# An encoder block on one core: a head cut into halves, q before v in the order of projections, and the first square on two engines

## The chip, the core and the metric

The kernel runs on one core of a Trainium2 chip. A core has five engines that work in parallel, each through its own instruction stream in order: TensorE (PE; its weight loads are shown as PEld), VectorE (DVE), ScalarE (ACT), GpSimd (POOL) and SyncE (SP), which here only issues DMA transfers. They meet in semaphores: an instruction waits until a count is reached. The metric is the device time in microseconds, the median over runs.

## The reference

One layer of a streaming encoder over 512 tokens of width 1024, in float32:

```
u = rmsnorm(h, g_pre_mix)                    # mean over the row of u*u, then rsqrt
proj = u @ w_in                              # qa ka va qb kb vb qc kc vc
ya = diff_attention(qa, ka, va, ...)         # 4 heads x 2 maps, blocks of 128 queries
yb = sliding_window_sink_attention(qb, kb, vb, ...)   # 8 heads, 2 shared k/v
yc = chunk_band_attention(qc, kc, vc, ...)   # 8 heads
gates = sigmoid(u @ w_gate + b_gate)         # three gates
h = h + rmsnorm((gates * projections of ya, yb, yc) @ w_out, g_post_mix)
h = h + rmsnorm(conv_ffn(rmsnorm(h, g_pre_ffn)), g_post_ffn)
```

## The kernel before, in words

Every engine's program is written out by hand; there is no scheduler. To keep float32 precision, each operand is split in a high part (float32r) and a low part, and a product takes three matmuls, hi*hi, hi*lo and lo*hi (`triple`, L2299 to L2301, on the attention's projections). One such triple over one of eight blocks of 128 inputs is called a **step**; a projection tile (128 output columns for all 512 tokens) is eight steps.

**The head.** SyncE loads the four token tiles (128 tokens each) and the first weight tiles into a ring of four. ScalarE squares a token tile with the sum over the row (`square`, L1028), GpSimd turns the sum into 1/r.m.s. (`rstd`, L869 and L872), VectorE scales the tile (L1587 for the first, L1570), TensorE transposes it (L2338 for the first tile, L2318), ScalarE copies the high half out of PSUM (L1042, L1044, L1032) and VectorE makes the low half (L1594, L1576). The square of the third token tile is VectorE's (L1597). A weight tile is split by ScalarE (high, L1018) and GpSimd (low, L862). Before the transposes of the first tile TensorE spreads the gain over the partitions by matmul (L2332) and does transposes of an identity that serve nothing but to keep it running (L2326). Then come the products of the first two value tiles, token tile by token tile (`value_products`, L2484).

**The attention** goes through 12 units (4 of branch A, 4 of C, 4 of B) of four query tiles each: 48 **slots**, numbered 0 to 47. In a slot TensorE does some projection steps, the product of the last slot's probabilities with v (`pv`), the scores of the next slot (`qk`, L2382 and L2383), and the transposes of this slot's probabilities (`turn_probs`, L2474). VectorE adds the bias and takes the row's extremum (L1771), makes low halves of the last probabilities (L1687), and later normalises; ScalarE takes the exponential. The table `GEMM_ORDER` gives the order of the projection tiles, with the unit in the name (`q3` is the query tile of unit 3), and `SLOT_CUTS` how many steps each slot of a unit does, as cumulated counts; slot -1 stands for what is done before the first scores.

A projection tile goes to one of two PSUM banks in turn, so a tile may start only when the tile two places before it in the order has left its bank:

```
kind = TILES[g - 2][0]
pe.wait_ge(proj_act, g - 1)                                   # copied by ScalarE
if kind in "qk":
    pe.wait_ge(proj_lo, QK_TILES.index(g - 2) + 1)            # split by VectorE
```

ScalarE copies a finished tile at the end of its own slot (`proj_out`, L1065 for q, L1074 for k). VectorE makes the low half of a q tile at the end of the slot in which the tile ends (L1660); that of a k tile (L1666, L1672 for the last) it makes one slot later, after that slot's softmax input (L1771) and the low halves of the last probabilities (L1687). The first scores of a unit wait for both. What comes after the attention (mixing of the branches, output projection, feed-forward with fewer, combined products) is not touched.

Of the kernel before, what the change touches and what calls it, by code (L numbers as in the profile page):

```python
# [23 lines left out]
ALU = mybir.AluOpType  # L24
# [4 lines left out]
P = 128  # L29
SEQ, D = 512, 1024  # L30
CHUNK = 64
KT = D // P
# [6 lines left out]
RING = 4  # L39


GEMM_ORDER = ("va0 vb0 q0 k0 q1 k1 v2 q2 k2 v3 q3 k3 v4 q4 k4 v5 q5 k5 v6 q6 k6 v7 q7 k7 v8 k8 q8 "
              "gate0 q9 gate1 gate2 q10 gate3 gate4 q11 gate5 gate6 gate7")
SLOT_CUTS = ((0, 5, 11, 17, 23),) + 3 * ((0, 5, 11, 17, 24),) + 4 * ((0, 5, 10, 17, 24),) + (
    (0, 6, 11, 17, 23), (0, 5, 11, 16, 22), (0, 5, 11, 16, 22), (0, 3, 7, 10, 14))
SPLIT_AHEAD = RING + 2
WARM_UP = (11, 4, 1)

LO_PIECES = 4
# [77 lines left out]
def attention_gemms():  # L127


    tiles = []  # L130
    for word in GEMM_ORDER.split():
        kind = word.rstrip("0123456789")
        tiles.append((kind, int(word[len(kind):])))
    flat = [(g, k) for g in range(len(tiles)) for k in range(KT)]
    steps, at = {-1: flat[:RING * KT]}, RING * KT
    for u, cuts in enumerate(SLOT_CUTS):
        for qt in range(TT):
            steps[4 * u + qt] = flat[at + cuts[qt]:at + cuts[qt + 1]]
        at += cuts[TT]
    finish = {t: s for s, st in steps.items() for t, k in st if k == KT - 1}  # L140
    return tiles, steps, finish
# [24 lines left out]
def build_encoder(nc, x, w_in, lambda_q1, lambda_k1, lambda_q2, lambda_k2, subln_g, t5_table, sinks,  # L166
# [16 lines left out]
    with ExitStack() as ctx:  # L183
# [273 lines left out]


        x_loaded = [sem(f"x_loaded{t}") for t in range(TT)]
        small_loaded = [sem(f"small_loaded{i}") for i in range(7)]  # L460
        raw_loaded = [sem(f"raw_loaded{r}") for r in range(RING)]
        bias_loaded = [sem(f"bias_loaded{r}") for r in range(4)]
        dist_stored = sem("dist_stored")
# [3 lines left out]
        stored = sem("stored")  # L467
        w_hi_done = sem("w_hi_done")
        w_lo_done = sem("w_lo_done")
        xs_first = sem("xs_first")  # L470
        first_turned = sem("first_turned")
        u_first_hi = sem("u_first_hi")
# [156 lines left out]
        def _(sp):  # L629
# [4 lines left out]
            load_x(1)  # L634

            def load_small():
                sp.dma_start(t5_in, t5_table).then_inc(small_loaded[0], 16)
                sp.dma_start(crel_in, c_rel_table[0].rearrange("(a p) h -> p a h", p=64)).then_inc(small_loaded[1], 16)
                sp.dma_start(conv_in[:, 0:3, :], conv_w[0].rearrange("c (j n) -> j c n", n=P)).then_inc(small_loaded[3], 16)
                sp.dma_start(conv_in[:, 3, :], conv_b[0].rearrange("(j n) -> j n", n=P)).then_inc(small_loaded[3], 16)  # L640
                sp.dma_start(bgate_in, b_gate[0].rearrange("(j n) -> j n", n=P)).then_inc(small_loaded[3], 16)
                for i, v in enumerate((lambda_q1, lambda_k1, lambda_q2, lambda_k2)):
                    sp.dma_start(lam_in[:, i, :], v[0].partition_broadcast(P)).then_inc(small_loaded[4], 16)
                sp.dma_start(sink[:], sinks[0].partition_broadcast(P)).then_inc(small_loaded[6], 16)
                sp.dma_start(sub_raw[:], subln_g[0].rearrange("(n a) -> n a", a=1)).then_inc(small_loaded[5], 16)

            def load(t, r, dst, src):

# [12 lines left out]
            def by_k_wide(t, r, src):  # L661

                dst = raw[:, r, :].rearrange("p (k n) -> p k n", n=2 * P)
                load(t, r, (dst[:, 0:2, :], dst[:, 2:4, :]), (src[:, 0:2, :], src[:, 2:4, :]))

            def by_row(t, r, src):

# [181 lines left out]
        def _(pool):  # L849
# [15 lines left out]
            def rstd(n, t):  # L865

                c = norm_count(n, t)
                pool.wait_ge(squares, c)
                pool.tensor_scalar(norm_ms[:, n, t:t + 1], norm_ss[:, n, t:t + 1], 1.0 / D, EPS,  # L869
                                   ALU.mult, ALU.add).then_inc(mean_done, 1)  # L870
                pool.wait_ge(mean_done, c)
                pool.tensor_tensor(norm_rstd[:, n, t:t + 1], norm_ms[:, n, t:t + 1], minus_half[:, 0:1],  # L872
                                   ALU.pow).then_inc(rstd_done, 1)
# [13 lines left out]

            rstd(0, 0)
            rstd(0, 1)
            w_lo(0, 0)  # L890
            pool.wait_ge(w_hi_done, 2)
            w_lo_quarter(1, 0)
            rstd(0, 2)
# [120 lines left out]
        def _(act):  # L1014
# [19 lines left out]

            act.dma_start(g_row, g_pre_mix).then_inc(small_loaded[2], 16)
            act.wait_ge(x_loaded[0], 16)
            square(0, 0, x_tok[:, 0, :])
            act.wait_ge(x_loaded[1], 16)
            square(0, 1, x_tok[:, 1, :])
            w_hi_at(0)  # L1040
            act.wait_ge(first_turned, 1)
            act.copy(u_hi[:, 0:4, 0:P], turned_tokens(0, 0)[:, 0:4, :]).then_inc(u_first_hi, 1)  # L1042
            act.wait_ge(xs_turned, 1)
            act.copy(u_hi[:, 4:8, 0:P], turned_tokens(0, 0)[:, 4:8, :]).then_inc(u_hi_done, 1)  # L1044
            w_hi_at(1)
# [518 lines left out]
        def _(dve):  # L1564
# [15 lines left out]
            dve.memset(ones_rows, 1.0).then_inc(ones_set, 1)  # L1580
            dve.memset(pages[CHUNK:P, QK_PG + 2:QK_PG + 8:5, :].bitcast(F32), 0.0).then_inc(q_lo_cleared, 1)
            dve.memset(pages[0:CHUNK, Q_LO_PG:Q_LO_PG + 2, :].bitcast(F32), 0.0).then_inc(q_lo_cleared, 1)
            dve.wait_ge(rstd_done, 1)
            for part in range(2):
                c = slice(512 * part, 512 * (part + 1))
# [5 lines left out]
            for part in range(2):  # L1591
# [2 lines left out]
                dve.tensor_tensor(u_lo[:, ks, 0:P], turned_tokens(0, 0)[:, ks, :], u_hi[:, ks, 0:P].bitcast(F32), sub)\  # L1594
                   .then_inc(u_lo_done if part else u_first_lo, 1)
            dve.wait_ge(x_loaded[2], 16)
            dve.tensor_tensor_reduce(tmp, x_tok[:, 2, :], x_tok[:, 2, :], 1.0, 0.0, ALU.mult, ALU.add,  # L1597
                                     norm_ss[:, 0, 2:3]).then_inc(squares, 1)
            u_low(1, 0)
# [5 lines left out]
            def tables():  # L1605
# [21 lines left out]
                dve.tensor_tensor(lam_dif[:], lam_exp[:, 1:2], lam_exp[:, 0:1], sub).then_inc(lam_done, 1)  # L1627
                dve.wait_ge(lam_done, 1)
                dve.tensor_scalar(neg_lam[:], lam_dif[:], -LAM_INIT, None, ALU.add).then_inc(lam_done, 1)
                dve.wait_ge(small_loaded[5], 16)  # L1630
                dve.tensor_scalar(sub_col[:], sub_raw[:], 1.0 - LAM_INIT, None, ALU.mult).then_inc(lam_done, 1)
                dve.wait_ge(small_loaded[6], 16)
                dve.tensor_scalar(neg_sink[:], sink[:], -1.0, None, ALU.mult).then_inc(lam_done, 1)
                dve.wait_ge(lam_done, 4)
                dve.wait_ge(mask_done, 1)
# [660 lines left out]
        def _(pe):  # L2296
# [5 lines left out]

            def turn_tables():

                for i, loads in ((0, 1), (1, 1), (3, 3)):
                    pe.wait_ge(small_loaded[i], 16 * loads)
                pe.transpose(psum[0:12, O_BANK, 0:32], t5_in, ident[0:32, 0:32])
                for c in range(4):
                    pe.transpose(psum[:, O_BANK, 32 + 44 * c:76 + 44 * c], conv_in[:, c, :], ident[0:44, 0:44])
                pe.transpose(psum[:, O_BANK, 208:232], bgate_in, ident[0:24, 0:24])  # L2310
                for a in range(5):
                    last = pe.transpose(psum[0:8, O_BANK + 1, 64 * a:64 * a + 64], crel_in[:, a, :], ident[0:64, 0:64])
                last.then_inc(tables_turned, 1)
# [174 lines left out]
                return mm  # L2488

            first, second, both = range(4), range(4, KT), range(KT)  # L2490
            pe.wait_ge(u_first_hi, 1)
            pe.wait_ge(w_hi_done, 1)
            value_products(0, u_hi, whi, first)
            turn_tokens(1, 0, x_tok[:, 1, :])
            pe.wait_ge(u_first_lo, 1)
            value_products(0, u_lo, whi, first)
# [408 lines left out]
```

## Time and profile before

| what | value |
|---|---|
| median of 3 runs | 847.74 us (846.5 to 848.87) |
| the profiled execution, its time | 847.32 us |
| its span, first to last instruction | 845.5 us |
| TensorE busy | 833.3 us, 99% of the span |
| VectorE busy | 651.2 us, 77% |
| ScalarE busy | 478.9 us, 57% |
| GpSimd busy | 399.9 us, 47% |
| mean granted TensorE clock | 0.996 of full speed |

The times of all rows are counted from the start of the span. The span lies inside the device time; 1.8 us of the profiled execution lie around it. The granted clock is a share of 2.4 GHz, so 0.50 is 1.2 GHz.

### The profile page before, as it was taken

What the parts mean: (1) busy time and instruction counts of PE and PEld (TensorE: products, weight loads), DVE (VectorE), ACT (ScalarE), POOL (GpSimd) and SP (SyncE); (2) the same over time, 40 slices, a digit from 0 to 9 for tenths busy, and PEclk for the clock granted to TensorE, in tenths of its full rate; (3) what the DMA queues carried; (4) which work ended last, traced back from release to release, by engine and by line L of the source; (5) the groups of instructions that cost most, each with busy time, mean ns of one, the idle gap of its engine ahead of it and who ended that gap; (6) DMA issues with size and microseconds to landing.
All of it is one profiled execution on the core that took longest, in us unless ns stands there. A gap on an engine that the chain in (4) does not pass through costs nothing.

```text
span 845.5 us, 13419 instructions
## 1 busy us (share of the span) xinstructions
PE 833.3 (99%) x4701; PEld 728.2 (86%) x4701; DVE 651.2 (77%) x1261; ACT 478.9 (57%) x904; POOL 399.9 (47%) x511
## 2 busy tenths in 40 slices
PE   8899999999999999999999999999999999999997
PEld 7788888888888888999998889899999999988885
DVE  6567777888876777975544279988888888999995
ACT  5456656777766754544444446455565656555662
POOL 6454434424443437887667434766565656010002
PEclk9999999999999999999999999999999999999999
DMA  7621233232223213333334741555553434396584
GB/s 232 178 75 53 73 99 99 74 99 81 68 74 79 64 52 98 89 113 113 116 109 166 224 158 49 170 168 171 167 175 114 131 110 137 130 325 216 176 290 153
DMA packets 138055, 111.35 MB, mean 132 GB/s; under 512 B 7591, under 2 KB 121199, under 8 KB 136708
## 3 DMA queue, kind: packets, MB, share of 16 engines
q1 hardware_dynamic: 136362, 102.05, 39.5%
q0 software_dynamic: 720, 5.24, 1.7%
q10 hardware_dynamic: 906, 3.20, 1.0%
q8 instruction: 38, 0.62, 0.3%
q14 instruction: 29, 0.24, 0.1%
HBM read 97.05 MB, written 13.42 MB: 131 GB/s over the span
## 4 chain that ended last, share of the span: by engine, by line
PE 96%; DVE 2%; DMA 1%; ACT 1%; POOL 0%; issue 0%; SPq 0%; DVEq 0%
PE banks L2299 24%; PE banks L2301 24%; PE banks L2300 24%; PE banks L2598 3%; PE banks L2599 3%; PE banks L2600 3%; PE banks L2474 2%; PE banks L2382 2%; PE banks L2383 2%; PE banks L2769 1%; PE banks L2768 1%; PE banks L2767 1%; PE banks L2446 1%; PE banks L2484 1%; PE banks L2453 1%; DMA ring_raw<-in_w_in_dram 1%
## 5 line engine op out<-in xcount | busy, mean ns | idle before, releaser
L862 POOL TENSOR_TENSOR ring_lo<-ring_raw,ring_hi 128x256 fp32r<-128x256 f32 x380 | 311.2, 851 | 283.4 <-ACT ring_hi L1018 283.1
L2299 PE MATMUL banks<-u_hi,ring_hi 128*128 128x512 f32 (+1 forms) x580 | 222.7, 384 | 0.0
L2301 PE MATMUL banks<-u_hi,ring_lo 128*128 128x512 f32 (+1 forms) x580 | 217.9, 376 | 0.0
L2300 PE MATMUL banks<-u_lo,ring_hi 128*128 128x512 f32 (+1 forms) x580 | 217.6, 375 | 0.0
L2301 PEld LDWEIGHTS banks<-u_hi,ring_lo 128*128 128x128 f32 x580 | 109.4, 189 | 20.2
L2300 PEld LDWEIGHTS banks<-u_lo,ring_hi 128*128 128x128 f32 x580 | 109.9, 189 | 18.1
L2299 PEld LDWEIGHTS banks<-u_hi,ring_hi 128*128 128x128 f32 x580 | 109.7, 189 | 17.9
L1018 ACT CAST ring_hi<-ring_raw 128x1024 fp32r<-128x1024 f32 x96 | 100.2, 1044 | 40.0 <-PE banks L2301 23.6
L2120 DVE SCALAR_TENSOR_TENSOR wide<-banks,cols,wide 128x511 f32<-128x511 f32 x88 | 64.6, 744 | 3.5 <-ACT wide L1381 1.6
L2299 PE MATMUL banks<-pages,ring_hi 128*128 128x512 f32 (+1 forms) x180 | 61.2, 340 | 0.0
L2300 PE MATMUL banks<-pages,ring_hi 128*128 128x512 f32 (+1 forms) x180 | 61.2, 340 | 0.0
L2301 PE MATMUL banks<-pages,ring_lo 128*128 128x512 f32 (+1 forms) x180 | 61.1, 340 | 0.0
L1170 ACT ACTIVATE scratch<-scratch,negmax 128x193 f32<-128x193 f32 (+5 forms) x96 | 49.5, 517 | 10.6 <-DVE negmax L1771 10.0
L869 POOL TENSOR_SCALAR norm_ms<-norm_ss 128x1 f32<-128x1 f32 x15 | 4.5, 302 | 99.1 <-ACT pages L1028 98.8
L2299 PE MATMUL banks<-ring_hi,pages 128*128 128x512 f32 x112 | 44.0, 393 | 0.0
L2301 PE MATMUL banks<-ring_hi,pages 128*128 128x512 f32 x112 | 43.6, 390 | 0.0
L2300 PE MATMUL banks<-ring_lo,pages 128*128 128x512 f32 x112 | 43.6, 389 | 0.0
L1381 ACT ACTIVATE wide<-banks,cols 128x512 f32<-128x512 f32 x40 | 31.0, 775 | 21.1 <-DVE banks L2094 13.4
L944 POOL TENSOR_TENSOR ring_lo<-ring_raw,ring_hi 128x256 fp32r<-128x256 f32 x44 | 37.2, 864 | 11.7 <-ACT ring_hi L1409 11.7
L1771 DVE CUSTOM_DVE_ANT_0 scratch<-banks,scratch 128x128 f32<-128x128 f32 (+3 forms) x64 | 28.9, 486 | 14.8 <-PE banks L2474 13.8
L1118 ACT CAST pages<-banks 128x256 fp32r<-128x256 f32 (+5 forms) x32 | 17.9, 561 | 35.9 <-PE banks L2474 35.5
L2301 PEld LDWEIGHTS banks<-pages,ring_lo 128*128 128x128 f32 x180 | 34.2, 190 | 3.8
(334 smaller groups left out, 2021.0 us busy)
## 6 DMA issues: line engine op xcount, KB each, us to landing
ring_raw<-in_w_ffn_up_dram SPq DMA_DIRECT2D x88, 256.0 KB, 3.5
ring_raw<-in_w_in_dram SPq DMA_DIRECT2D x60, 256.0 KB, 3.4
ring_raw<-in_w_ffn_down_dram SPq DMA_DIRECT2D x55, 256.0 KB, 3.7
ring_raw<-in_w_gate_dram SPq DMA_DIRECT2D x48, 256.0 KB, 3.3
split_tokens<-pages SPq DMA_DIRECT2D x5, 1024.0 KB, 6.8
pages<-split_tokens POOLq DMA_DIRECT2D x5, 1024.0 KB, 5.8
ring_raw<-in_w_out_dram SPq DMA_DIRECT2D x16, 256.0 KB, 3.1
second_tokens<-wide SPq DMA_DIRECT2D x10, 384.0 KB, 4.0
```

Source lines behind the costliest of these rows:

```text
L862: last = pool.tensor_tensor(wlo[:, r, c], raw[:, r, c], whi[:, r, c].bitcast(F32), ALU.subtract)
L944: last = pool.tensor_tensor(dst[:, c], src[:, c], hi[:, c].bitcast(F32), ALU.subtract)
L1018: act.copy(whi[:, r, :], raw[:, r, :]).then_inc(w_hi_done, 1)
L1170: act.activation(p_out, p_in, ACT.Exp, scale=-1.0, bias=negmax[:, s % 2, m:m + 1], accum_out=rowsum[:, s % 2, m:m + 1]).then_inc(exp_done, 1)
L1381: act.activation(wide[:, 4 + 2 * j + c, :], psum[:, 2 * j + c, :], ACT.Identity, scale=cols[:, 88 + fc:89 + fc], bias=cols[:, 132 + fc:133 ...
L1771: dve.tensor_tensor_reduce(scratch[:, P_PAGE + m, c0:c0 + n], psum[:, SC_BANK + m, 0:n], scratch[:, BIAS_PAGE + b % 4, j0:j0 + n], -1.0, c ...
L2120: dve.scalar_tensor_tensor(out=y[:, back:SEQ], in0=psum[:, 2 * j + c, 0:SEQ - back], scalar=tap, in1=y[:, back:SEQ], op0=ALU.mult, op1=ALU ...
L2299: pe.matmul(out, lhs_hi, rhs_hi, start=start, stop=False)
L2300: pe.matmul(out, lhs_hi, rhs_lo, start=False, stop=False)
L2301: return pe.matmul(out, lhs_lo, rhs_hi, start=False, stop=stop)
L2598: pe.matmul(dst, w_h, u_h, start=False, stop=False, skip_group_check=True)
L2599: pe.matmul(dst, w_h, u_l, start=False, stop=False, skip_group_check=True)
```

## The change

In the head, the first weight tile's load is cut in three DMAs, its first half has a semaphore of its own, and ScalarE, GpSimd and TensorE take that half first. The square of the first token tile is done by ScalarE on columns 0 to 511 and by VectorE on columns 512 to 1023; VectorE's result already holds 1/D and EPS, and GpSimd's first mean adds it. In the order of the projections, q comes before v in every unit from 2 on, and k8 after v8. The first five steps of q1 move ahead of the first scores, and the last four units get other counts. The loads of small tables get fewer semaphores.

```diff
-GEMM_ORDER = ("va0 vb0 q0 k0 q1 k1 v2 q2 k2 v3 q3 k3 v4 q4 k4 v5 q5 k5 v6 q6 k6 v7 q7 k7 v8 k8 q8 "
+GEMM_ORDER = ("va0 vb0 q0 k0 q1 k1 q2 v2 k2 q3 v3 k3 q4 v4 k4 q5 v5 k5 q6 v6 k6 q7 v7 k7 q8 v8 k8 "
               "gate0 q9 gate1 gate2 q10 gate3 gate4 q11 gate5 gate6 gate7")
 SLOT_CUTS = ((0, 5, 11, 17, 23),) + 3 * ((0, 5, 11, 17, 24),) + 4 * ((0, 5, 10, 17, 24),) + (
-    (0, 6, 11, 17, 23), (0, 5, 11, 16, 22), (0, 5, 11, 16, 22), (0, 3, 7, 10, 14))
+    (0, 5, 10, 15, 20), (0, 5, 10, 15, 20), (0, 5, 10, 15, 20), (0, 4, 8, 12, 16))
+STEPS_AHEAD = 5
...
-    steps, at = {-1: flat[:RING * KT]}, RING * KT
+    at = RING * KT + STEPS_AHEAD
+    steps = {-1: flat[:at]}
...
-                load(t, r, (dst[:, 0:2, :], dst[:, 2:4, :]), (src[:, 0:2, :], src[:, 2:4, :]))
+                if t == 0:
+                    sp.dma_start(dst[:, 0:2, :], src[:, 0:2, :]).then_inc(first_raw, 16)
+                    load(t, r, (dst[:, 2, :], dst[:, 3, :]), (src[:, 2, :], src[:, 3, :]))
+                else:
+                    load(t, r, (dst[:, 0:2, :], dst[:, 2:4, :]), (src[:, 0:2, :], src[:, 2:4, :]))
...
                 pool.wait_ge(squares, c)
-                pool.tensor_scalar(norm_ms[:, n, t:t + 1], norm_ss[:, n, t:t + 1], 1.0 / D, EPS,
+                rest = EPS
+                if c == 1:
+                    pool.wait_ge(first_square, 1)
+                    rest = norm_ms[:, n, t:t + 1]
+                pool.tensor_scalar(norm_ms[:, n, t:t + 1], norm_ss[:, n, t:t + 1], 1.0 / D, rest,
...
-            w_lo(0, 0)
+            pool.wait_ge(first_half_hi, 1)
+            w_lo_quarter(0, 0)
+            w_lo_quarter(0, 1)
+            pool.wait_ge(w_hi_done, 1)
+            w_lo_quarter(0, 2)
+            w_lo_quarter(0, 3).then_inc(w_lo_done, 1)
...
-            square(0, 0, x_tok[:, 0, :])
+            square(0, 0, x_tok[:, 0, 0:512], 512)
             act.wait_ge(x_loaded[1], 16)
             square(0, 1, x_tok[:, 1, :])
-            w_hi_at(0)
+            act.wait_ge(first_raw, 16)
+            act.copy(whi[:, 0, 0:512], raw[:, 0, 0:512]).then_inc(first_half_hi, 1)
             act.wait_ge(first_turned, 1)
             act.copy(u_hi[:, 0:4, 0:P], turned_tokens(0, 0)[:, 0:4, :]).then_inc(u_first_hi, 1)
+            act.wait_ge(raw_loaded[0], 32)
+            act.copy(whi[:, 0, 512:1024], raw[:, 0, 512:1024]).then_inc(w_hi_done, 1)
...
+            dve.wait_ge(x_loaded[0], 16)
+            dve.tensor_tensor_reduce(tmp[:, 0:512], x_tok[:, 0, 512:1024], x_tok[:, 0, 512:1024], 1.0 / D, EPS,
+                                     ALU.mult, ALU.add, norm_ms[:, 0, 0:1]).then_inc(first_square, 1)
             dve.wait_ge(rstd_done, 1)
...
-                for i, loads in ((0, 1), (1, 1), (3, 3)):
-                    pe.wait_ge(small_loaded[i], 16 * loads)
+                pe.wait_ge(small_loaded[3], 5 * 16)
...
+            pe.wait_ge(first_half_hi, 1)
             pe.wait_ge(u_first_hi, 1)
+            value_products(0, u_hi, whi, range(2))
             pe.wait_ge(w_hi_done, 1)
-            value_products(0, u_hi, whi, first)
+            value_products(0, u_hi, whi, range(2, 4))
```

The added lines shift the numbers: L2299 to L2301 become L2324 to L2326, L2382 becomes L2406, L2474 becomes L2498, VectorE's split of k L1666 becomes L1691.

On TensorE, after the last step of k0, before the change:

```order
L2299 MATMUL banks<-u_hi,ring_hi 128x512
L2300 MATMUL banks<-u_lo,ring_hi 128x512
L2301 MATMUL banks<-u_hi,ring_lo 128x512
L2382 MATMUL banks<-pages 128x128 [waits proj_lo,q_lo_cleared]
L2383 MATMUL banks<-pages 128x128
```

and at the same place of the changed kernel, from the last step of k0 on:

```order
L2324 MATMUL banks<-u_hi,ring_hi 128x512
L2325 MATMUL banks<-u_lo,ring_hi 128x512
L2326 MATMUL banks<-u_hi,ring_lo 128x512
L2324 MATMUL banks<-u_hi,ring_hi 128x512 [waits v_lo,proj_lo,proj_act,w_lo_done]
L2325 MATMUL banks<-u_lo,ring_hi 128x512
```

The first step of q1, with its waits, now stands where the first scores stood; four more steps follow it, and then the scores (L2406) with the wait they had.

On TensorE, the beginning of slot 7 (the rows ahead are the scores of slot 7 and the transposes of slot 6), before the change:

```order
L2383 MATMUL banks<-pages 128x512
L2474 MATMUL banks<-ident,scratch 128x128 [waits probs_lo,probs_ready]
L2474 MATMUL banks<-ident,scratch 128x128 x2
L2299 MATMUL banks<-u_hi,ring_hi 128x512 [waits proj_lo,proj_act,w_lo_done]
L2300 MATMUL banks<-u_lo,ring_hi 128x512
```

and of the changed kernel:

```order
L2407 MATMUL banks<-pages 128x512
L2498 MATMUL banks<-ident,scratch 128x128 [waits probs_lo,probs_ready]
L2498 MATMUL banks<-ident,scratch 128x128 x2
L2324 MATMUL banks<-u_hi,ring_hi 128x512
L2325 MATMUL banks<-u_lo,ring_hi 128x512
L2326 MATMUL banks<-u_hi,ring_lo 128x512
L2324 MATMUL banks<-u_hi,ring_hi 128x512
L2325 MATMUL banks<-u_lo,ring_hi 128x512
L2326 MATMUL banks<-u_hi,ring_lo 128x512
L2324 MATMUL banks<-u_hi,ring_hi 128x512
L2325 MATMUL banks<-u_lo,ring_hi 128x512
L2326 MATMUL banks<-u_hi,ring_lo 128x512
```

Before, v3 starts the slot and its wait for VectorE is for q2 (ended in slot 5). Now the slot begins with the last three steps of q3, and the row behind these is `L2324 MATMUL banks<-u_hi,ring_hi 128x512 [waits proj_lo,proj_act,w_lo_done]`: v3, whose wait is for k2 (ended in the first step of slot 6). VectorE's rows of that slot keep their order. The same pair of places is in slots 11, 15, 19, 23 and 27, one unit on each time, and in slot 31 with q9 and k8.

On ScalarE, the head, before the change (`ring_hi` and `ring_raw` are the weight ring, `pages,norm_ss` the square with its sum):

```order
L1028 ACTIVATE pages,norm_ss<-scratch 128x1024 [waits x_loaded0]
L1028 ACTIVATE pages,norm_ss<-scratch 128x1024 [waits x_loaded1]
L1018 CAST ring_hi<-ring_raw 128x1024 [waits raw_loaded0]
L1042 CAST u_hi<-banks 128x4x128 [waits first_turned]
L1044 CAST u_hi<-banks 128x4x128 [waits xs_turned]
```

and of the changed kernel:

```order
L1046 ACTIVATE pages,norm_ss<-scratch 128x512 [waits x_loaded0]
L1046 ACTIVATE pages,norm_ss<-scratch 128x1024 [waits x_loaded1]
L1059 CAST ring_hi<-ring_raw 128x512 [waits first_raw]
L1061 CAST u_hi<-banks 128x4x128 [waits first_turned]
L1063 CAST ring_hi<-ring_raw 128x512 [waits raw_loaded0]
L1065 CAST u_hi<-banks 128x4x128 [waits xs_turned]
```

The copy of the transposed tokens (`first_turned`) now stands behind half of the weight tile instead of the whole.

## Rows read from the trace of the kernel before

**Rows 1.** The page, its first line and its first part (busy us, share, instructions).

```profile
span 845.5 us, 13419 instructions
...
PE 833.3 (99%) x4701; PEld 728.2 (86%) x4701; DVE 651.2 (77%) x1261; ACT 478.9 (57%) x904; POOL 399.9 (47%) x511
```

**Rows 2.** Who waited for whom, TensorE alone: total us, times, longest.

```profile
PE banks L2382 <- DVE pages L1666: 2.8, 1, 2.8
...
PE banks L2484 <- ACT u_hi L1042: 1.3, 1, 1.3
```

**Rows 3.** The timeline from 37.2 to 44.4 us: start, duration, engine, line, operands, [idle before].

```profile
37.26 0.39 PE L2301 MATMUL banks<-u_hi,ring_lo 128*128 128x512 f32 x1
...
37.69 1.17 ACT L1074 CAST pages<-banks 64x512 fp32r<-64x512 f32 x2 [3.02 <-PE banks L2301]
...
38.89 1.39 DVE L1666 TENSOR_TENSOR pages<-banks,pages 64x512 fp32r<-64x512 f32 x2 [3.49 <-ACT pages L1074]
...
40.43 0.30 PE L2382 MATMUL banks<-pages 128*128 128x128 f32 x1 [2.78 <-DVE pages L1666]
...
41.12 0.73 PE L2299 MATMUL banks<-u_hi,ring_hi 128*128 128x512 f32 x1
...
44.15 0.39 PE L2300 MATMUL banks<-u_lo,ring_hi 128*128 128x512 f32 x1
```

**Rows 4.** Two stretches of TensorE: length, busy us, granted clock, DMA share, GB/s.

```profile
8.00:10.00 2.00, 0.71 (x6) 1.00 1.07 423
...
41.00:42.00 1.00, 1.00 (x4) 0.50 1.02 244
```

**Rows 5.** The timeline of slot 7 (unit 1, fourth query tile).

```profile
79.51 0.49 PE L2474 MATMUL banks<-ident,scratch 128*128 128x128 f32 x3
...
79.75 0.48 PE L2299 MATMUL banks<-u_hi,ring_hi 128*128 128x512 f32 x1
...
80.03 0.69 DVE L1771 CUSTOM_DVE_ANT_0 scratch<-banks,scratch 128x512 f32<-128x512 f32 x1 [0.26 <-PE banks L2474]
...
81.53 0.56 DVE L1687 TENSOR_TENSOR pages<-banks,pages 128x384 fp32r<-128x384 f32 x1 [0.19 <-ACT pages L1118]
...
81.92 0.39 PE L2299 MATMUL banks<-u_hi,ring_hi 128*128 128x512 f32 x1
...
82.12 1.39 DVE L1666 TENSOR_TENSOR pages<-banks,pages 64x512 fp32r<-64x512 f32 x2
```

**Rows 6.** The timeline of slot 19 (unit 4, fourth query tile).

```profile
150.27 0.48 PE L2299 MATMUL banks<-u_hi,ring_hi 128*128 128x512 f32 x1
...
151.78 0.95 DVE L1687 TENSOR_TENSOR pages<-banks,pages 128x768 fp32r<-128x768 f32 x1
...
152.43 0.39 PE L2299 MATMUL banks<-u_hi,ring_hi 128*128 128x512 f32 x1
...
152.76 1.39 DVE L1666 TENSOR_TENSOR pages<-banks,pages 64x512 fp32r<-64x512 f32 x2
```

**Rows 7.** The timeline of the head, 4 to 20 us.

```profile
7.40 0.66 PE L2338 MATMUL banks<-ident,scratch 128*128 128x128 f32 x4
...
9.41 0.58 ACT L1042 CAST u_hi<-banks 128x512 fp32r<-128x512 f32 x1
...
10.04 0.74 PE L2484 MATMUL banks<-ring_hi,u_hi 128*128 128x256 f32 x4 [1.33 <-ACT u_hi L1042]
...
11.22 1.55 DVE L1597 CUSTOM_DVE_ANT_0 wide<-scratch 128x1024 f32<-128x1024 f32 x1
...
12.74 1.23 DVE L1576 TENSOR_TENSOR u_lo<-banks,u_hi 128x1024 fp32r<-128x1024 f32 x1
...
14.96 1.12 PE L2484 MATMUL banks<-ring_hi,u_lo 128*128 128x256 f32 x8
```

**Rows 8.** The timeline in slot 46, 299.5 to 301 us.

```profile
299.69 0.39 PE L2301 MATMUL banks<-u_hi,ring_lo 128*128 128x512 f32 x1
...
300.24 0.74 PE L2453 MATMUL banks<-pages 128*128 128x256 f32 x4 [0.16 <-DVE pages L1692]
```

More of the change, by code:

```diff
@@ L459, in build_encoder @@
         x_loaded = [sem(f"x_loaded{t}") for t in range(TT)]
-        small_loaded = [sem(f"small_loaded{i}") for i in range(7)]
+        small_loaded = [sem(f"small_loaded{i}") for i in range(5)]
         raw_loaded = [sem(f"raw_loaded{r}") for r in range(RING)]
@@ L469, in build_encoder @@
         w_lo_done = sem("w_lo_done")
+        first_raw = sem("first_raw")
+        first_square = sem("first_square")
+        first_half_hi = sem("first_half_hi")
         xs_first = sem("xs_first")
@@ L636, in load_small @@
             def load_small():
-                sp.dma_start(t5_in, t5_table).then_inc(small_loaded[0], 16)
-                sp.dma_start(crel_in, c_rel_table[0].rearrange("(a p) h -> p a h", p=64)).then_inc(small_loaded[1], 16)
+                sp.dma_start(t5_in, t5_table).then_inc(small_loaded[3], 16)
+                sp.dma_start(crel_in, c_rel_table[0].rearrange("(a p) h -> p a h", p=64)).then_inc(small_loaded[3], 16)
                 sp.dma_start(conv_in[:, 0:3, :], conv_w[0].rearrange("c (j n) -> j c n", n=P)).then_inc(small_loaded[3], 16)
@@ L643, in load_small @@
                     sp.dma_start(lam_in[:, i, :], v[0].partition_broadcast(P)).then_inc(small_loaded[4], 16)
-                sp.dma_start(sink[:], sinks[0].partition_broadcast(P)).then_inc(small_loaded[6], 16)
-                sp.dma_start(sub_raw[:], subln_g[0].rearrange("(n a) -> n a", a=1)).then_inc(small_loaded[5], 16)
+                sp.dma_start(sink[:], sinks[0].partition_broadcast(P)).then_inc(small_loaded[1], 16)
+                sp.dma_start(sub_raw[:], subln_g[0].rearrange("(n a) -> n a", a=1)).then_inc(small_loaded[0], 16)
             def load(t, r, dst, src):
@@ L1596, in _ @@
             dve.wait_ge(x_loaded[2], 16)
+            dve.wait_ge(first_square, 1)
             dve.tensor_tensor_reduce(tmp, x_tok[:, 2, :], x_tok[:, 2, :], 1.0, 0.0, ALU.mult, ALU.add,
@@ L1629, in tables @@
                 dve.tensor_scalar(neg_lam[:], lam_dif[:], -LAM_INIT, None, ALU.add).then_inc(lam_done, 1)
-                dve.wait_ge(small_loaded[5], 16)
+                dve.wait_ge(small_loaded[0], 16)
                 dve.tensor_scalar(sub_col[:], sub_raw[:], 1.0 - LAM_INIT, None, ALU.mult).then_inc(lam_done, 1)
-                dve.wait_ge(small_loaded[6], 16)
+                dve.wait_ge(small_loaded[1], 16)
                 dve.tensor_scalar(neg_sink[:], sink[:], -1.0, None, ALU.mult).then_inc(lam_done, 1)
```

## The prediction

> **What bounds the kernel now.** I read the page first. Its first part has TensorE busy 833.3 of 845.5 us [rows 1], so a change can only bring back TensorE's idle time and slow stretches, or add some. Next I read the list of who waited for whom, cut to TensorE. Before the final norm it holds one large wait, 2.8 us at L2382, where the first scores wait for VectorE's split of the k0 projection; the head adds 1.3 us at L2484 [rows 2]. Then I read the timeline at these places. Around 38 us the last k0 product starts at 37.26, ScalarE copies k0 out of PSUM in 1.17 us, VectorE makes the low halves in 1.39 us, and the scores start at 40.43 [rows 3]. A second thing is seen only there: the seven products from 41.12 to 44.15 take 3.03 us. Nine take 2.17 us in an ordinary slot (79.75 to 81.92) [rows 5], so seven should take 1.69. The table by stretch has the granted clock at 0.50 in 41:42, that is 1.2 instead of 2.4 GHz, after the engine had stood idle for 2.78 us; in 8:10, with a wait of 1.33 us, it stays at 1.00 [rows 2, 4]. From there to the end of attention TensorE waits for almost nothing. So any new wait inside that stretch is a loss in full, with no slack to take it up.
>
> **The change, part by part.**
>
> *Five steps moved ahead of the first scores.* A step is three products, so by the rate above 0.72 us, five about 3.6. They are q1's, whose inputs are long there. In the old run the scores come 2.93 us after k0's products are through (37.26 plus one product of 0.24, to 40.43) [rows 3, 5]. The five steps cover all of it, with some 0.6 us over; if they ran short, only the missing part would be lost. The work is only moved, so the sum of steps stays, and the gain is the hole, 2.93, and the slow stretch behind it, 3.03 - 1.69 = 1.34: **-4.3 us**. The lower end is 2.7, the recorded wait with the slow stretch kept.
>
> *The head.* TensorE's first real product starts at 10.04 behind ScalarE's copy of 9.41, which is queued behind the copy of the whole first weight tile; the four transposes it copies started at 7.40 and took 0.66 [rows 7]. With half the tile copied earlier, that copy can start at about 8.06, so 1.35 us sooner. Half of this is lost again one place on. Products of token tile 1 with u_lo started at 14.96; they need VectorE's subtraction of 12.74 to 13.97, which stands behind the square of token tile 2 at 11.22 [rows 7]. The DMA engines are full then (share 1.07 in 8:10 [rows 4]) and SyncE issues one DMA more, so I let that square start no earlier. With 0.15 us from VectorE's end to TensorE's start (38.89 + 1.39 to 40.43 [rows 3]) the products start at 14.12: **-0.85 us**. Bounds: 1.35 if tile 2 was there earlier, 0.4 if the added DMA delays it by one issue.
>
> *The square shared by ScalarE and VectorE.* VectorE's half has a near row in the 128x512 reduce, 0.69 us [rows 5], so r.m.s. and scaling can come some 0.3 us sooner. But the transposes that wait for the scaling stand behind the gain products and warm-up transposes, which fill TensorE up to 7.40 [rows 7], and only the second half of them moves. The three cut copies and products add a fixed cost each on engines that wait there anyway. GpSimd's first mean now waits for both halves; queued behind it is only the r.m.s. of the same tile and the work that waits for that. The small tables' loads share one semaphore, which TensorE awaits where it awaited three before: no cost. I book nothing here beyond the 0.85; without that cover it would be -0.3.
>
> *The last two units.* Unit 11 gets four steps in slots that had three. The wait at 300.24 (the product before started at 299.69 and needs 0.24) goes: **-0.3 us**, from 0 to -0.3 [rows 8].
>
> *The order q, v, k instead of v, q, k.* This is the term that decides. A projection tile may start only when the tile two before it, which used the same PSUM bank, has been copied out, and for a q or k tile also split by VectorE (`bank_free`). Before, v(n) came two after q(n-1), split long ago, and the tile two after k(n-1) was q(n), which starts one or more slots after VectorE's split. Now v(n) itself stands two after k(n-1). k2 ends in slot 6 and VectorE splits a k always in the middle of the next slot, behind that slot's softmax input and the low halves of the probabilities. v3 is now due in that same slot 7, after three steps. In the old run slot 7 begins on TensorE at 79.75; three steps on is 81.92; VectorE's split of k2 runs from 82.12 to 83.51 [rows 5]. With the 0.15 us to restart, v3 starts at 83.66: a wait of 1.74. There VectorE was 0.19 us late for ScalarE, whose k2 copy stood behind a weight copy; that tile's copy moves out of slot 6, so the split can come about 0.23 sooner (probability halves right after the softmax input): 1.5. In the three-block units the same distance is 152.76 + 1.39 + 0.15 - 152.43 = 1.87 [rows 6], and there ScalarE was not late. The order shows this in slots 7, 11, 15 (first kind), in 19, 23, 27 (second), and once more in slot 31, where q9 stands two after k8 and VectorE's slot is of the second kind. VectorE's place in a slot hangs on TensorE's transposes at its beginning, so the wait comes back in each unit. Sum: 3 x 1.5 + 4 x 1.87 = **+12.0 us**, from 11 (no time to restart) to 12.7 (1.74 in the first three).
> Behind the waiting product stand on TensorE the rest of the slot's steps, then pv, the next scores and the transposes; ScalarE and VectorE wait for those, so they get slack and TensorE gets none. k(n), two after q(n), starts at the fifth step of the following slot and q's split is done by then: no wait.
>
> **Sum.** -4.3 - 0.85 - 0.3 + 12.0 = +6.5 us. The profiled execution took 847.32 us, its span is 845.5 [rows 1]; the median of the three runs, 847.74, is 0.4 above it (all three in the table above). So 853.9 for a profiled execution, and about **854 us**. Its own range: least 11 - 4.3 - 1.35 - 0.3 = +5, most 12.7 - 2.7 - 0.4 = +9.6, so 852 to 857.5.
>
> **The rivals.**
> *The split of k comes in time* (ends faster). If VectorE reaches k's split in the slot where it ends, or runs ahead of TensorE by about 2 us, the seven waits vanish: -5.45, about 842 us. It decides at 0.8 us a wait (5.45 / 7): below, the kernel gets faster. For it: VectorE is idle at the slot's start until the transposes, and k now ends five steps sooner. Against: in program order the split stands behind softmax input that waits for just those transposes, in all seven slots. Chance 0.10.
>
> *The waits slow the clock too.* Idle 2.78 us brought 1.2 GHz, idle 1.33 did not [rows 2, 4]; 1.5 to 1.9 lies between, nearer the lower. If each of the seven is followed by a stretch like that after 40.43, 7 x 1.34 = 9.4 more: 863 us; if only the four longer ones, 859. The Trainium skill (TensorE: Matmul & The Clock Gate, section "HAM oscillation — how this bites in real kernels") tells of kernels whose array falls back to half clock at every wait between bursts and pays the warming up each time; by that rule the case would be 863. The stretch at 41:42 agrees with it, the one at 8:10 does not. Chance 0.13.
>
> *The two sides cancel.* If the waits are about 0.8 to 1 us, because VectorE's probability halves come earlier still, the kernel stays within 0.3% (845.2 to 850.3; 0.3% is about what a measurement of it can tell from no change): near 848. Chance 0.06.
>
> **How the numbers follow.** Forecast 0.71, clock 0.13, cancelled 0.06, in time 0.10. Faster 0.10, same 0.06, slower 0.84. The forecast's own 852 to 857.5 is widened to 850 for waits a little shorter than priced, and to 860 for a clock that falls in some of the waits; that leaves the rivals' far ends out.
>
> **What the new profile would show.** Right: TensorE's waits list a line of the projection products (L2324) behind VectorE's k split (L1691) some seven times, 1.5 to 1.9 us each, in all 11 to 13; the 2.8 us at the first scores is gone and the granted clock near 40 us is 1.00; the first product at about 8.06 + 0.58 = 8.7 instead of 10.04 [rows 7]. Wrong: no such line, which leaves a faster kernel; or a clock under 1.00 behind these waits, a slower one. It would also be wrong if the first scores still waited after the five steps, by up to 4.3.

## The result, and the profile after

The changed kernel takes 853.41 us (median of 4 runs, 853.26 to 853.78) where the kernel before took 847.12 (4 runs, 846.15 to 848.87) in the same comparison: a ratio of 1.0073, 95% interval 1.0054 to 1.0091. It is slower by 0.7%. Its profiled execution took 853.78 us, 6.46 more than that of before.

The page of after, its span and its first part (they answer to [rows 1]):

```profile
span 852.0 us, 13423 instructions
...
PE 832.9 (98%) x4701; PEld 726.2 (85%) x4701; DVE 652.8 (77%) x1263; ACT 478.1 (56%) x905; POOL 401.0 (47%) x511
```

TensorE is as busy as before (833.3, now 832.9), so the longer span is idle time. Whom it waited for says where (total us, times, longest; against [rows 2]):

```profile
PE banks L2324 <- DVE pages L1691: 9.0, 6, 1.7
PE banks L2324 <- DVE pages L1697: 1.6, 1, 1.6
...
PE banks L2793 <- ACT banks L1569: 0.4, 1, 0.4
PE banks L2362 <- DVE scratch L1611: 0.4, 1, 0.4
PE banks L2508 <- ACT u_hi L1050: 0.2, 1, 0.2
```

The 2.8 us at the first scores and the 0.2 us in slot 46 are gone. In their place stand seven waits of a projection product (L2324) for VectorE's split of a k tile (L1691, and L1697 for k8). One of the first kind in the timeline of slot 7, which answers to [rows 5], and one of the second in slot 19, to [rows 6] (start, duration, engine, line, operands, [idle before]):

```profile
78.16 0.55 DVE L1712 TENSOR_TENSOR pages<-banks,pages 128x384 fp32r<-128x384 f32 x1
...
78.59 0.40 PE L2326 MATMUL banks<-u_hi,ring_lo 128*128 128x512 f32 x1
...
78.74 1.39 DVE L1691 TENSOR_TENSOR pages<-banks,pages 64x512 fp32r<-64x512 f32 x2
...
80.28 0.47 PE L2324 MATMUL banks<-u_hi,ring_hi 128*128 128x512 f32 x1 [1.29 <-DVE pages L1691]
```

```profile
153.76 0.39 PE L2326 MATMUL banks<-u_hi,ring_lo 128*128 128x512 f32 x1
...
154.33 1.39 DVE L1691 TENSOR_TENSOR pages<-banks,pages 64x512 fp32r<-64x512 f32 x2
...
155.86 0.47 PE L2324 MATMUL banks<-u_hi,ring_hi 128*128 128x512 f32 x1 [1.71 <-DVE pages L1691]
```

The row behind a product starts 0.23 us after it when nothing is waited for. So the first wait costs 80.28 - 78.59 - 0.23 = 1.46 us, the second 1.87; the recorded idle time is 0.16 less, since a product's row in the trace is 0.39 to 0.40 long and the next one starts 0.23 behind its start. By start times the seven cost 3 x 1.46 + 3 x 1.87 + 1.75 (slot 31) = **11.7 us**.

At the first scores (against [rows 3, 4]) VectorE's split of k0 is through before TensorE gets there, and the clock stays up. The second fence is the table by stretch (length, busy us of PE, PEld, DVE, ACT, POOL with counts, granted clock, DMA share, GB/s); its last two rows are the stretches round the two waits above:

```profile
37.03 1.39 DVE L1691 TENSOR_TENSOR pages<-banks,pages 64x512 fp32r<-64x512 f32 x2 [3.50 <-ACT pages L1095]
...
38.34 0.39 PE L2324 MATMUL banks<-u_hi,ring_hi 128*128 128x512 f32 x1
...
39.02 0.22 PE L2406 MATMUL banks<-pages 128*128 128x128 f32 x1
```

```profile
38.00:40.00 2.00, 2.00 (x13) 1.72 (x12) 0.94 (x5) 0.27 (x1) 0.00 (x0) 1.00 0.70 188
40.00:44.00 4.00, 4.00 (x22) 3.40 (x21) 1.04 (x4) 3.94 (x9) 2.38 (x4) 1.00 0.01 2
76.00:82.00 6.00, 4.71 (x23) 3.55 (x22) 5.52 (x13) 5.70 (x12) 1.80 (x2) 1.00 0.00 0
152.00:158.00 6.00, 4.29 (x19) 3.22 (x18) 5.78 (x11) 5.80 (x13) 1.72 (x3) 1.00 0.01 3
```

In the head (against [rows 7]) the first product starts at 8.50 instead of 10.04, and token tile 1's products with u_lo at 13.01 instead of 14.96:

```profile
6.27 1.41 DVE L1611 SCALAR_TENSOR_TENSOR scratch<-scratch,norm_rstd,banks 128x512 f32<-128x512 f32 x2 [1.17 <-POOL norm_rstd L885]
...
7.07 0.66 PE L2362 MATMUL banks<-ident,scratch 128*128 128x128 f32 x4 [0.35 <-DVE scratch L1611]
...
8.50 0.94 PE L2508 MATMUL banks<-ring_hi,u_hi 128*128 128x256 f32 x4
...
10.15 1.44 DVE L1622 CUSTOM_DVE_ANT_0 wide<-scratch 128x1024 f32<-128x1024 f32 x1
...
13.01 1.12 PE L2508 MATMUL banks<-ring_hi,u_lo 128*128 128x256 f32 x8
```

Where the 6.4 us between the two profiled executions arise is read from four marks on TensorE: the first q0 product, the first scores, the first product of the branches' mixing, and the last product. Of before (the first scores are in [rows 3]) and then of after:

```profile
26.58 0.40 PE L2299 MATMUL banks<-u_hi,ring_hi 128*128 128x512 f32 x1
...
316.76 0.40 PE L2299 MATMUL banks<-pages,ring_hi 128*128 128x512 f32 x1
...
839.23 0.39 PE L2769 MATMUL banks<-ring_hi,pages 128*128 128x512 f32 x1
```

```profile
24.72 0.40 PE L2324 MATMUL banks<-u_hi,ring_hi 128*128 128x512 f32 x1
...
322.46 0.40 PE L2324 MATMUL banks<-pages,ring_hi 128*128 128x512 f32 x1
...
845.64 0.39 PE L2795 MATMUL banks<-ring_hi,pages 128*128 128x512 f32 x1
```

| stretch | before | after | difference, with the five steps (0.68 each, 38.34 to 39.02) put back | booked |
|---|---|---|---|---|
| head, to the first q0 product | 26.58 | 24.72 | -1.86 | -0.85 |
| to the first scores | 13.85 | 14.30 with five steps more | -2.95 | -2.93 |
| to the mixing | 276.33 | 283.44 with five steps fewer | +10.51 (seven waits 11.74, the rest -1.23) | +12.0 - 1.34 - 0.3 |
| to the last product | 522.47 | 523.18 | +0.71 | 0 |

Of the last row, some 0.5 us are one wait in the down-projection (L2793), which is in no other profile of this study.

### The profile page after: what moved, and what is told of

Same layout as the page of the kernel before. It is cut to its first block, busy times and chain, and to the rows that moved or that the text cites. A ratio compares the mean times of both kernels' runs of the same rounds, so it can differ in the third digit from the quotient of the medians.

```text
span 852.0 us, 13423 instructions
## 1 busy us (share of the span) xinstructions
PE 832.9 (98%) x4701; PEld 726.2 (85%) x4701; DVE 652.8 (77%) x1263; ACT 478.1 (56%) x905; POOL 401.0 (47%) x511
## 4 chain that ended last, share of the span: by engine, by line
PE 87%; DVE 9%; DMA 2%; issue 1%; ACT 0%; DVEq 0%; POOL 0%; POOLq 0%
PE banks L2324 21%; PE banks L2326 21%; PE banks L2325 21%; PE banks L2626 3%; PE banks L2625 3%; PE banks L2624 3%; PE banks L2498 2%; PE banks L2407 2%; PE banks L2406 2%; DMA ring_raw<-in_w_ffn_down_dram 1%; PE banks L2793 1%; PE banks L2794 1%; PE banks L2795 1%; PE banks L2508 1%; PE banks L2470 1%; DVE scratch L1796 1%
## 5 line engine op out<-in xcount | busy, mean ns | idle before, releaser
L2324 PE MATMUL banks<-u_hi,ring_hi 128*128 128x512 f32 (+1 forms) x580 | 222.6, 384 | 10.6 <-DVE pages L1691 9.0
L2326 PE MATMUL banks<-u_hi,ring_lo 128*128 128x512 f32 (+1 forms) x580 | 217.5, 375 | 0.0
L2324 PEld LDWEIGHTS banks<-u_hi,ring_hi 128*128 128x128 f32 x580 | 109.3, 188 | 31.0 <-issue 13.4
L2326 PEld LDWEIGHTS banks<-u_hi,ring_lo 128*128 128x128 f32 x580 | 109.2, 188 | 20.1
L2324 PE MATMUL banks<-pages,ring_hi 128*128 128x512 f32 (+1 forms) x180 | 61.2, 340 | 0.0
L2326 PE MATMUL banks<-pages,ring_lo 128*128 128x512 f32 (+1 forms) x180 | 61.1, 340 | 0.0
L1796 DVE CUSTOM_DVE_ANT_0 scratch<-banks,scratch 128x128 f32<-128x128 f32 (+3 forms) x64 | 28.9, 489 | 26.9 <-PE banks L2498 25.7
L2324 PE MATMUL banks<-ring_hi,pages 128*128 128x512 f32 x112 | 44.0, 393 | 0.0
L2326 PE MATMUL banks<-ring_hi,pages 128*128 128x512 f32 x112 | 43.6, 390 | 0.0
L2326 PEld LDWEIGHTS banks<-pages,ring_lo 128*128 128x128 f32 x180 | 34.2, 190 | 3.8
```

The source lines that it names most:

```text
L1796: dve.tensor_tensor_reduce(scratch[:, P_PAGE + m, c0:c0 + n], psum[:, SC_BANK + m, 0:n], scratch[:, BIAS_PAGE + b % 4, j0:j0 + n], -1.0, c ...
L2324: pe.matmul(out, lhs_hi, rhs_hi, start=start, stop=False)
L2326: return pe.matmul(out, lhs_lo, rhs_hi, start=False, stop=stop)
```

## The experiments

All times are medians, and the ratios are to the kernel before, run between them on the same chip (846.73 us for the order alone, k split at once, other counts and the head alone; 846.63 for the other four).

**The order alone.** The kernel before with the new order and nothing else:

```diff
-GEMM_ORDER = ("va0 vb0 q0 k0 q1 k1 v2 q2 k2 v3 q3 k3 ... v8 k8 q8 "
+GEMM_ORDER = ("va0 vb0 q0 k0 q1 k1 q2 v2 k2 q3 v3 k3 ... q8 v8 k8 "
```

> The kernel before with one line changed: the order of the projection tiles (q, v, k from unit 2 on, k8 after v8); old head, no steps ahead, old counts. Theory O, the prediction's words: the order is what puts v(n) two behind k(n-1), so TensorE waits 1.5 to 1.9 us for VectorE's split of k in seven units, about +12, 859 us. Theory S: the tile two behind k(n-1) is at the same distance in either order (v3 here, q3 before); only the five steps moved ahead bring it from the second step of slot 8 into slot 7, where the split is made. Then no wait stands behind that split, and the time is that of before, 847 us, within 1.

Measured 850.27 us, ratio 1.0033 (1.0017 to 1.0049). TensorE's waits in it (L2382 is the first scores, unchanged):

```profile
PE banks L2382 <- DVE pages L1666: 2.8, 1, 2.8
...
PE banks L2446 <- DVE scratch L1743: 1.2, 1, 1.2
...
PE banks L2405 <- DVE scratch L1817: 0.8, 2, 0.4
```

No product waits for a k split. Theory O falls: in the list, the tile two behind k(n-1) is q(n) in the old order and v(n) in the new, at the same distance. What brings it from slot 8 into slot 7, where the split is made, are the five steps moved ahead. Theory S had that right and the time not: the order costs some 2.8 us by itself (1.4 to 4.1), by other waits, which make 2.4 us by start times. The largest is in slot 17: q5 now ends in slot 16 (in slot 17 before), so VectorE splits it ahead of slot 17's softmax input, and the last result of branch A (L1743), which stands behind that, comes late for TensorE:

```profile
139.72 0.68 DVE L1660 SCALAR_TENSOR_TENSOR pages<-banks,pages 64x512 fp32r<-64x512 f32 x1 [0.40 <-ACT pages L1065]
...
140.94 0.69 DVE L1660 SCALAR_TENSOR_TENSOR pages<-banks,pages 64x512 fp32r<-64x512 f32 x1 [0.54 <-ACT pages L1065]
...
144.87 0.48 PE L2446 MATMUL banks<-pages 128*128 128x256 f32 x2 [1.15 <-DVE scratch L1743]
```

None of these waits is in the changed kernel, where q5 ends in slot 15. Ahead of the first of the two of 0.4 us at L2405, VectorE's row L1817 (101.47) waits 1.28 us for GpSimd, which has a weight tile to split from 97.32 to 100.18; what brings this about stays open. In this execution the slow stretch behind the first scores was also longer than before, clock 0.50 in 40 to 45 us and 0.72 in 45 to 47; TensorE's products up to there are the same in both kernels, so this part of its profiled time is not put down to the order.

The reverse, five steps ahead with the old order, was not run. By the program's text it would stand still: v3 would end in slot 7, ScalarE's copy of it waits until TensorE has turned v2 out of the same buffer, which comes at the end of slot 8, and ahead of that k3, two behind v3, waits for the copy. So by that text the order is what allows the five steps; that the five steps bring the waits is shown by this run and by three steps ahead below.

**k split at once.** The changed kernel, with VectorE's split of k at the end of the slot in which k ends:

```diff
-                return TILES[g][0] == "q"
+                return TILES[g][0] in "qk"
```

> The changed kernel, with VectorE's split of a k tile at the end of the slot in which the tile ends (as it does for q), ahead of the next slot's softmax input. Theory W: the seven waits are the whole loss; they vanish, and 853.4 - 11.7 = 841.7 us. Rival: the split of 1.39 us now delays the softmax input of those seven slots, the probabilities come late, and TensorE waits at the transposes of the next slot for up to as much, 7 x 1.39 = 9.7: 851 us.

Measured 843.08 us, ratio 0.995 (0.9931 to 0.997): faster than both kernels. Theory W holds. From the first q0 product to the mixing its profiled execution is 11.2 us shorter than that of the changed kernel: the 11.7 of the seven waits, less one new wait. All seven are gone; one wait is new in the attention, 0.5 us in slot 20 (L2418), where q6's split (155.51 to 157.42) stands ahead of the softmax input and the low halves of the probabilities. Slot 7, and then the waits that are new:

```profile
77.77 0.49 PE L2498 MATMUL banks<-ident,scratch 128*128 128x128 f32 x3
...
78.34 1.39 DVE L1691 TENSOR_TENSOR pages<-banks,pages 64x512 fp32r<-64x512 f32 x2 [0.30 <-ACT pages L1095]
...
79.76 0.69 DVE L1796 CUSTOM_DVE_ANT_0 scratch<-banks,scratch 128x512 f32<-128x512 f32 x1
```

```profile
PE banks L2508 <- ACT ring_hi L1036: 0.8, 1, 0.8
PE banks L2418 <- DVE pages L1712: 0.5, 1, 0.5
```

The softmax input (L1796) of slot 7 now starts 2.0 us behind the transposes (L2498), where it started 0.5 behind them in the changed kernel, and TensorE, with seven steps to do there, does not notice. The 0.8 us at L2508 is in the head, where the second weight tile came late in this execution. Its first q0 product starts at 26.06, in the changed kernel at 24.72; this is most of the 1.8 us by which the profiled run lies above the 841.7 expected.

**Other counts.** The changed kernel, with shorter slots in units 0 and 1, so that v3 starts a slot later:

```diff
-SLOT_CUTS = ((0, 5, 11, 17, 23),) + 3 * ((0, 5, 11, 17, 24),) + ...
-    (0, 5, 10, 15, 20), (0, 5, 10, 15, 20), (0, 5, 10, 15, 20), (0, 4, 8, 12, 16))
+SLOT_CUTS = ((0, 5, 11, 16, 21), (0, 5, 10, 16, 22)) + 2 * ((0, 5, 11, 17, 24),) + ...
+    (0, 5, 10, 16, 21), (0, 5, 10, 16, 21), (0, 5, 11, 16, 22), (0, 4, 8, 12, 16))
```

> The changed kernel with other counts of steps by slot: units 0 and 1 do four steps fewer in all, so that v3 and each later tile that stands two behind a k starts with the first step of the slot after k's split; the last four units take the four steps. Theory W: the seven waits vanish, 853.4 - 11.7 = 841.7 us. Rival: the four shorter slots of units 0 and 1 leave TensorE waiting for the softmax, up to 4 x 0.72 = 2.9 us: 844.6.

Measured 846.05 us, ratio 0.9997 (0.9985 to 1.001). The seven waits vanish, and the short slots of units 0 and 1 cost nothing, so the rival was wrong; but four new waits come in slots 20, 24, 28 and 16, which neither theory named:

```profile
PE banks L2418 <- DVE pages L1712: 3.4, 4, 1.3
```

By start times they cost 4.0 us, nearly all of the 4.4 by which the time lies above 841.7. q6 now ends with the last step of slot 19, and q5, q7 and q8 with that of slots 15, 23 and 27. The copy and the split of q (L1685, L1660 in the kernel before) stand ahead of the next softmax input, and the transposes of v (L2418) wait for the low halves (L1712) behind it. In slot 24:

```profile
178.82 1.38 DVE L1685 SCALAR_TENSOR_TENSOR pages<-banks,pages 64x512 fp32r<-64x512 f32 x2
...
180.66 1.22 DVE L1712 TENSOR_TENSOR pages<-banks,pages 128x1024 fp32r<-128x1024 f32 x1
...
182.03 0.63 PE L2418 MATMUL banks<-ident,v_feat 128*128 128x128 f32 x4 [1.17 <-DVE pages L1712]
```

The wait has gone from one split to the other.

**Three steps ahead.** The changed kernel with two steps fewer ahead. Units 9 and 10 take one of them each, and the first unit's counts are spread otherwise:

```diff
-SLOT_CUTS = ((0, 5, 11, 17, 23),) + ...
+SLOT_CUTS = ((0, 6, 13, 18, 23),) + ...
-    (0, 5, 10, 15, 20), (0, 5, 10, 15, 20), (0, 5, 10, 15, 20), (0, 4, 8, 12, 16))
+    (0, 5, 10, 15, 20), (0, 5, 10, 15, 21), (0, 5, 10, 15, 21), (0, 4, 8, 12, 16))
-STEPS_AHEAD = 5
+STEPS_AHEAD = 3
```

> The changed kernel with three steps ahead of the first scores instead of five (first unit's counts 0, 6, 13, 18, 23; the last units take the two steps). Theory S (the distance between k's split and the tile two behind it is set by the steps ahead): two steps more stand in front of each wait, 1.44 us by TensorE's rate; the recorded waits 1.29 to 1.30 (three), 1.70 to 1.71 (three) and 1.58 fall to 0 and to 0.26 or less, so some 10 us come back; the hole at the first scores is 2.93 - 3 x 0.72 = 0.8. Near 844 us. Theory O (the order by itself makes the waits): they stay at 1.3 to 1.7 and the hole comes on top, 854 us.

Measured 847.96 us, ratio 1.0016 (1.0005 to 1.0027). The waits follow the steps, as S has it, and not the order:

```profile
PE banks L2324 <- DVE pages L1691: 1.7, 6, 0.4
...
PE banks L2418 <- DVE pages L1712: 1.3, 2, 0.7
...
PE banks L2406 <- DVE pages L1691: 0.7, 1, 0.7
PE banks L2324 <- DVE pages L1697: 0.2, 1, 0.2
```

Recorded, the seven fall from 10.6 to 1.9 us. The time is 4 us above S's 844. The first three fall to 0.22 and not to 0 (0.37 by start times): ScalarE's copy of k2 starts at 76.69 behind a weight copy of 75.75, where it started at 75.78 in the changed kernel, so that the split starts at 78.99 and not 78.74; and two steps take 1.37 us, less than the 1.46 of the wait. Each wait left pays its restart, and 1.3 us come back at L2418, as with the other counts.

**The split made longer.** One half of k's split done twice, as here, and in a second kernel both halves, `(0, 1, 0, 1)`; the numbers written are the same:

```diff
-                    for m in range(2):
+                    for i, m in enumerate((0, 1, 0) if n >= 2 else (0, 1)):
+                        if i >= 2:
+                            dve.wait_ge(first_square, 2 * (n - 2) + 3)
...
-                    for g2 in range(2):
+                    for i, g2 in enumerate((0, 1, 0)):
```

> The changed kernel with one half of VectorE's split of k2 to k8 made a second time (the same numbers written again, behind a semaphore), 0.7 us more in front of each of the seven waits: these become 2.0 us (three) and 2.4 (four). If each microsecond of the split is one of the whole and the granted clock stays at 1.00: 853.4 + 7 x 0.75 = 858.7. If the clock falls behind waits of this length as it does behind the 2.78 us of before (1.34 us lost there): 7 x 1.34 more, 868, or with only the four longer ones 864.

> The same with both halves of the split made twice, 1.4 us more in front of each wait: 2.7 us (three) and 3.1 (four), as long as the wait of before that halved the clock. Clock unchanged: 853.4 + 7 x 1.45 = 863.6. If it falls to 0.50 behind each as it did behind 2.78 us (1.34 us lost): 873, more where the slow stretch is longer.

Measured 865.73 us, ratio 1.0221 (1.02 to 1.0242), and 870.21, ratio 1.0274 (1.0244 to 1.0304). The waits grow by what the split grows, to 2.03 and 2.31 to 2.46 us, and to 2.74 and 3.02 to 3.16. Both times lie some 7 us above the sum without a slower clock (858.7 and 863.6). The clock does fall, but not behind each wait. In the first kernel, behind the wait that ended at 107.25 (2.03 us) and behind that which ended at 190.81 (2.44 us):

```profile
107.50:111.00 3.50, 3.50 (x10) 2.71 (x10) 3.38 (x8) 1.16 (x2) 2.18 (x3) 0.52 0.04 10
191.00:194.00 3.00, 3.00 (x15) 2.49 (x15) 2.96 (x5) 1.71 (x3) 2.73 (x4) 1.00 0.02 5
```

and in the second, behind two waits of 2.74 us each (81.86 and 109.43):

```profile
82.00:84.00 2.00, 2.00 (x5) 1.61 (x6) 1.86 (x5) 0.58 (x1) 1.60 (x2) 0.50 0.00 0
109.00:112.00 3.00, 2.57 (x11) 2.17 (x12) 2.79 (x9) 1.14 (x2) 2.17 (x3) 1.00 0.02 5
```

In these profiled executions (865.19 and 866.40 us) it fell behind four of seven in the first kernel and two of seven in the second. They lie 6.5 and 2.8 us above the sums, 1.6 and 1.4 us for each fall, near the 1.34 lost in the kernel before. The other three executions of the second kernel had a lower mean clock (0.987 to 0.993, where the profiled one had 0.995) and were longer, which puts its median higher. What decides beside the length stays open.

**The head alone.** The changed kernel with the old order and the old counts, and:

```diff
-STEPS_AHEAD = 5
+STEPS_AHEAD = 0
```

> The changed kernel with the old order, the old counts and no steps ahead, so that only the head differs from before (first weight tile in two halves, first square on two engines, fewer semaphores). By the prediction's term -0.85: 846.3 us. By the start of the first q0 product in the two profiles (26.58 before, 24.72 after) -1.86: 845.3 us. If part of that is an earlier rise of the clock in that one execution (the two gain products took 3.16 us before and 2.35 after), in between.

Measured 846.19 us, ratio 0.9994 (0.9978 to 1.0009): -0.5 us, which fits -0.85 and does not exclude 0 or -1.86. The start of the first q0 product in the profiles tells more: 26.58 and 26.19 with the old head; 24.72, 26.06, 25.47, 25.15, 25.02, 25.37 and 24.88 with the new. The means are 26.4 and 25.2: -1.1, but the old head has only two profiles, and one execution differs from the next by as much.

**The whole first square on ScalarE.** The changed kernel without VectorE's half:

```diff
-            square(0, 0, x_tok[:, 0, 0:512], 512)
+            square(0, 0, x_tok[:, 0, :])
...
-            dve.tensor_tensor_reduce(tmp[:, 0:512], x_tok[:, 0, 512:1024], ...)
```

> The changed kernel without VectorE's half of the first square: ScalarE squares all 1024 columns of the first token tile as before. By the prediction's term (nothing, since the gain products fill TensorE) the time stays, 853.4 within what the head varies from run to run. Rival: the square's end is on the path now, since TensorE waited 0.35 us at the first transposes for VectorE's scaling in the changed kernel; then that wait grows by 0.2 to 0.35 us and the time with it, 853.7.

Measured 853.71 us, ratio 1.0082 (1.0065 to 1.0098), against 1.0073 (1.0054 to 1.0091) with the half: the 0.3 between the medians is what the rival gave, and the two intervals do not tell it from nothing. The one profile shows no wait for it. VectorE's scaling does start later, but in this execution the gain products ran longer, and TensorE had them and the warm-up transposes to do until then:

```profile
3.94 3.62 PE L2348 MATMUL banks<-wide 128*128 128x512 f32 x4
...
6.89 1.45 DVE L1604 SCALAR_TENSOR_TENSOR scratch<-scratch,norm_rstd,banks 128x512 f32<-128x512 f32 x2 [2.45 <-POOL norm_rstd L881]
...
7.86 0.60 PE L2354 MATMUL banks<-ident,scratch 128*128 128x128 f32 x4
```

## Why the prediction came out, and where it did not

**The forecast** was 854.0, the measured 853.41, slower as given. The bound was read rightly: nothing in the attention took up a new wait.

**Five steps ahead, -4.3.** The hole of 2.93 came back as 2.95 [rows 3], and the clock is 1.00 where it was 0.50 [rows 4]. Together with the last units the slow stretch gave 1.2 where 1.34 and 0.3 were booked. The price of a step, 0.72, was a little high: the nine products of [rows 5] hold the longer first one behind the transposes. In an unbroken row a step takes 0.68, so the five took 3.40 and not 3.6, and still covered the hole.

**The seven waits, +12.0.** Place, number and size are as forecast: slots 7, 11, 15, then 19, 23, 27, 31, by start times 1.46 and 1.87 (1.75 in slot 31) for 1.5 and 1.87, in all 11.7. The restart of 0.15 us is in the rows (78.74 + 1.39 to 80.28).

**The step that failed** is the one that names the cause: "*The order q, v, k instead of v, q, k.* This is the term that decides." With the order alone no product waits for k's split, and the time is 2.8 us longer by other waits; with the order kept and two steps fewer ahead, the seven waits fall from 10.6 to 1.9 us. The prediction named the tile that stands two behind k in either order, q(n) and v(n), and put it down to the order that v(n) comes due sooner. The place in the list is the same; the slot in which it comes due moved by the five steps that were booked as pure gain, "The work is only moved". The price held because it was read from the changed kernel's own slots, in which both edits are in; as to the cause this was luck. By the program's text (not run) a reader who had taken the order back to save 12 us would have had a program that stands still.

**The head, -0.85.** The mean over the profiles is -1.1, inside the bounds of -1.35 and -0.4; the profiled execution had -1.86, outside them. The square of token tile 2 was let start no earlier than 11.22, but no idle time stands before that row [rows 7], so it does not show when the tile came. In the changed kernel's profile the square started at 10.15: the tile was there, and the half that was to be lost again was not. In four of the seven profiles with the new head VectorE did wait there for the tile's DMA, 0.37 to 1.44 us, so this loss comes in some executions and not in others. The longest, in the kernel that splits k at once:

```profile
11.62 1.63 DVE L1622 CUSTOM_DVE_ANT_0 wide<-scratch 128x1024 f32<-128x1024 f32 x1 [1.44 <-DMA scratch<-in_x_dram]
```

**The shared square, 0.** The cover named for it, gain products up to 7.40 [rows 7], is not always there. In the changed kernel they were through at 6.28 and TensorE waited 0.35 us for the scaling; in the kernel with the whole square they ran to 7.6 and it did not wait for the scaling. The runs do not tell the term from 0, nor from the -0.3 that the prediction gave for the case without cover.

**The rivals.** That k's split comes in time did not happen by itself, but the version that makes it so has the 842 us of that rival within its error (843.08). The clock did not fall behind waits of 1.3 to 1.7 us; it was nearer than it looked, since at 2.03 us it fell in two of three. The Trainium skill (TensorE: Matmul & The Clock Gate, section "HAM oscillation — how this bites in real kernels") tells of a kernel whose array comes back at half clock after each wait between its bursts. That kernel's waits are some 3 to 5 us by the same section of the Trainium skill, longer than those that the prediction applied it to. The changed kernel's waits do not agree with it (clock 1.00 behind all seven); those of the lengthened splits do in six of fourteen.

**The pattern itself.** The Trainium skill (Perfetto Trace Analysis, section "Optimization Strategy") says that the same gap again and again on the engine that should be full can mean that SBUF or PSUM has no room for the next tile. The seven rows are such gaps, each for one of two banks; the trace agrees, and the room came from emptying the bank earlier, not from another bank.

## What to carry to other kernels

Work that is moved ahead pulls everything behind it nearer to what that waits for: for each buffer that is used in turn, work out again in which slot its next user comes due, and whether the one that empties it is through by then. When an edit has two parts, ask for each of them alone what it does to that distance, even if the sum is clear. If a wait appears because a buffer is emptied late, look first at where the emptying stands in its engine's program: here one word moved seven splits and brought 843 from 853 us.

## What the runs showed of the hardware

Behind TensorE's idle times of 1.29 to 1.71 us the granted clock stayed at 1.00 in all seven places of the changed kernel. Behind those of 2.03 to 2.46 us it fell to 0.50 in four of seven, and behind those of 2.74 to 3.16 us in two of seven, so a longer wait was not a surer one. At the first scores, behind 2.77 to 2.78 us, it fell in all three profiles that have that wait (the kernel before, the order alone, the head alone). The slow stretch behind the first scores also differed: from 40.43 to 44 us in the kernel before [rows 3, 4], to about 46 us with the order alone. The four gain products of the head took 3.16 us in the kernel before and from 2.04 to 3.62 in the others, though TensorE's rows ahead of them are the same and the granted clock is recorded as 1.00 in all ten profiles from 3.9 to 8 us; why stays open. A head's gain of 1 us can't be read from a single execution.
